# Modulation of the first block: which operand of the matrix product is stationary

**Profiler page.** One profiled execution on the slowest core, in us unless ns is written; L12 is line 12 of the kernel. 1 busy time (PEld: TensorE's weight loads), 2 busy tenths in 40 slices (PEclk: granted clock), 3 DMA queues, 4 the chain that ended last, 5 costly groups with the idle time before them and its releaser, 6 DMA issues.

```text
span 1480.5 us, 19532 instructions; the slowest of 8 cores (1445.1 to 1480.5 us)
## 1 busy us (share of the span) xinstructions
PE 1283.7 (87%) x7713; PEld 1159.1 (78%) x7713; DVE 899.6 (61%) x1320; ACT 510.8 (34%) x822; POOL 637.1 (43%) x326
## 2 busy tenths in 40 slices
PE   5899999789889988889969799989699898767777
PEld 1578889689889988879958689989598765567777
DVE  1577998133576668711122786645797653489984
ACT  1453111055435443411202464121610534344444
POOL 1142534434335433634644355666766400234443
PEclk8999999888899999988877799999699956889999
DMA  9946789554543554267767352432014600245564
GB/s 276 316 158 218 264 258 324 170 163 151 189 141 120 172 162 148 99 214 218 262 207 269 102 178 90 149 133 73 28 43 145 223 1 30 86 148 189 189 211 131
DMA packets 105402, 245.98 MB, mean 166 GB/s; under 512 B 9056, under 2 KB 50848, under 8 KB 100064
## 3 DMA queue, kind: packets, MB, share of 16 engines
q1 hardware_dynamic: 70832, 170.22, 36.4%
q10 hardware_dynamic: 34480, 74.53, 14.5%
HBM read 202.11 MB, written 42.60 MB: 165 GB/s over the span
## 4 chain that ended last, share of the span: by engine, by line
PE 52%; DVE 23%; DMA 10%; ACT 6%; issue 4%; POOL 2%; SPq 1%; ACTq 1%; DVEq 0%; POOLq 0%
PE pb L482 30%; DMA w_raw<-in_wall 4%; DVE f_cv L2242 3%; PE g L2559 2%; DVE r_lo L2029 2%; PE g L2435 2%; DMA mod_raw<-in_modt 2%; PE g L2363 1%; PE g L2302 1%; PE g L2634 1%; PE pb L2589 1%; DMA svt<-vt_d 1%; PE pb L2590 1%; PE pb L2705 1%; DMA vc<-proj_d 1%
## 5 line engine op out<-in xcount | busy, mean ns | idle before, releaser
L482 PE MATMUL pb<-xh,w_hi 128*128 128x320 f32 (+2 forms) x1112 | 378.6, 340 | 13.2 <-POOL xl L898 5.6
L482 PE MATMUL pb<-xh,w_lo 128*128 128x320 f32 (+2 forms) x1112 | 368.6, 331 | 0.0
L482 PE MATMUL pb<-xl,w_hi 128*128 128x320 f32 (+2 forms) x1112 | 367.9, 331 | 0.0
L812 POOL TENSOR_TENSOR w_hi<-w_raw,one 128x1024 fp32r<-128x1024 f32 x78 | 177.7, 2279 | 428.4 <-PE pb L482 338.4
L482 PEld LDWEIGHTS pb<-xh,w_hi 128*128 128x128 f32 x1112 | 221.6, 199 | 29.2 <-issue 7.1
L482 PEld LDWEIGHTS pb<-xh,w_lo 128*128 128x128 f32 x1112 | 221.8, 199 | 9.0 <-issue 0.4
L482 PEld LDWEIGHTS pb<-xl,w_hi 128*128 128x128 f32 x1112 | 220.7, 198 | 8.5
L815 POOL TENSOR_TENSOR w_lo<-w_raw,w_hi 128x1024 fp32r<-128x1024 f32 x78 | 216.9, 2780 | 6.1
L904 POOL TENSOR_TENSOR r_lo<-r_raw,r_hi 128x1024 fp32r<-128x1024 f32 x42 | 105.2, 2507 | 212.3 <-ACT r_hi L1362 212.3
L2589 PE MATMUL g<-ffn_hl,r_hi 128*128 128x260 f32 (+1 forms) x352 | 93.2, 299 | 39.4 <-DVE r_lo L2029 39.4
L2589 PEld LDWEIGHTS g<-ffn_hl,r_hi 128*128 128x128 f32 x352 | 70.3, 200 | 43.0 <-issue 41.7
(11 more groups left out here) (401 smaller groups left out, 2677.0 us busy)
## 6 DMA issues: line engine op xcount, KB each, us to landing
w_raw<-in_wall SPq DMA_DIRECT2D x86, 512.0 KB, 3.9
r_raw<-in_ring SPq DMA_DIRECT2D x84, 512.0 KB, 4.8
mod_later<-in_modw SPq DMA_DIRECT2D x28, 1024.0 KB, 9.9
proj_d<-stage ACTq DMA_DIRECT2D x40, 320.0 KB, 3.0
mod_raw<-in_modt SPq DMA_DIRECT2D x8, 1024.0 KB, 16.6
w_raw<-in_wall ACTq DMA_DIRECT2D x15, 512.0 KB, 8.5
svt<-vt_d ACTq DMA_DIRECT2D x14, 512.0 KB, 6.7
vc<-proj_d SPq DMA_DIRECT2D x10, 512.0 KB, 6.9
```

Of the source, the lines that this page charges most:

```text
L482: mm = pe.matmul(pb[bank][:, 0:n], w[:, b, wc:wc + P], x[:, k, tokens], start=(count == 0), stop=(count == total - 1))
L812: nc.gpsimd.tensor_tensor(w_hi[:, b, :], w_raw[:, b, :], one[:, 0:1].to_broadcast([P, 1024]), ALU.mult).then_inc(w_high, 1)
```

**Starting point.**

| | us |
|---|---|
| measured time, median of 3 | 1489.67 |
| the three times | 1485.67, 1489.67, 1489.9 |
| span of the profiled execution, slowest core | 1480.5 |
| spans of the 8 cores | 1445.1 to 1480.5 |
| TensorE busy | 1283.7 (87%) |
| VectorE busy | 899.6 (61%) |
| ScalarE busy | 510.8 (34%) |
| GpSimd busy | 637.1 (43%) |

**Reference program.**

```python
shift_x, scale_x, gate_x = jnp.split(jax.nn.silu(c) @ w_mod[l] + b_mod[l], 3, axis=-1)
shift_c, scale_c, gate_c = jnp.split(jax.nn.silu(c_ctx) @ w_mod[l] + b_mod[l], 3, axis=-1)
hc = rmsnorm(ctx, norm_g[l]) * (1.0 + scale_c) + shift_c
hx = rmsnorm(x, norm_g[l]) * (1.0 + scale_x) + shift_x
# projections of hc and hx by w_in, gated linear attention, pooling, output,
# then the second block: neighbourhood attention, gating, convolution, FFN
```

**Patch.** The two operands of the modulation's products change places: a 128x128 block of the weights is now stationary and the two conditions move, so each product gives two columns of 128 values in PSUM directly. The ScalarE copies, the transposes and the buffer `mod_row` are gone. The columns of the groups lie in four PSUM banks in turn (`mod_part`), and from group 4 on TensorE waits until VectorE has read group p - 4.

```diff
+        def mod_part(k, part):
+
+            bank = pb[k % 2][:, :] if k % 4 < 2 else g[:, 2 + k % 4, :]
+            return bank[:, 2 * part:2 * part + 2]
...
-            def mod_rows(p):
-
-                act.wait_ge(gemv, p + 1)
-                if p >= 2:
-                    act.wait_ge(mod_cols, p - 1)
-                act.activation(mod_row[:, p % 2, :], g[0:2, 4 + p % 2, 0:2 * P], ACT.Copy).then_inc(cond_ready, 1)
...
-            mod_rows(0)
-            mod_rows(1)
             act.wait_ge(x_in, 16)
             for t in range(KT):
                 start_squares(0, t)
-            mod_rows(2)
-            mod_rows(3)
             act.wait_ge(gain_ready, 1)
             start_root_of(0)
-            mod_rows(4)
-            mod_rows(5)
-            for k in range(3):
-                start_high(0, k)
-            mod_rows(6)
-            start_high(0, 3)
-            mod_rows(7)
-            for k in range(4, KT):
+            for k in range(KT):
                 start_high(0, k)
...
             def start_mods(k):
 
-                dve.wait_ge(mod_cols, k + 1)
+                dve.wait_ge(gemv, k + 1)
                 bm, ng = COL["b_mod"] + k, COL["norm_g"] + k
-                nc.vector.tensor_scalar(shift[:, :, k], pb[k % 2][:, 0:2], col[:, bm:bm + 1], None,
+                nc.vector.tensor_scalar(shift[:, :, k], mod_part(k, 0), col[:, bm:bm + 1], None,
                                         ALU.add).then_inc(gain_ready, 1)
-                nc.vector.tensor_scalar(gain[:, :, k], pb[k % 2][:, 2:4], scale_b[:, k:k + 1],
+                nc.vector.tensor_scalar(gain[:, :, k], mod_part(k, 1), scale_b[:, k:k + 1],
                                         col[:, ng:ng + 1], ALU.add, ALU.mult).then_inc(gain_ready, 1)
...
-            dve.wait_ge(cond_ready, 10)
+            dve.wait_ge(cond_ready, 2)
...
             def start_gemv(p):
 
                 pe.wait_ge(mod_in[p % 4], 16 * (p // 4) + 16)
-                if p >= 2:
-                    pe.wait_ge(cond_ready, p)
-                for k in range(KT):
-                    mm = pe.matmul(g[0:2, 4 + p % 2, 0:2 * P], cc[:, k, :], mod_raw[:, p % 4, k, :],
-                                   start=(k == 0), stop=(k == KT - 1))
+                if p >= 4:
+                    pe.wait_ge(gain_ready, 2 * (p - 4) + 4)
+                for part in range(2):
+                    for k in range(KT):
+                        mm = pe.matmul(mod_part(p, part), mod_raw[:, p % 4, k, P * part:P * part + P], cc[:, k, :],
+                                       start=(k == 0), stop=(k == KT - 1))
                 mm.then_inc(gemv, 1)
-
-            def start_columns(p):
-
-                pe.wait_ge(cond_ready, p + 2)
-                if p >= 2:
-                    pe.wait_ge(gain_ready, 2 * p)
-                for part in range(2):
-                    mm = pe.transpose(pb[p % 2][:, 2 * part:2 * part + 2], mod_row[:, p % 2, P * part:P * part + P],
-                                      mat[0:2, 0, 0:2])
-                mm.then_inc(mod_cols, 1)
...
             for p in range(1, 8):
                 start_gemv(p)
-                start_columns(p - 1)
                 if p == 3:
                     start_mean(0)
-            start_columns(7)
             pe.wait_ge(gain_ready, 18)
```

More of the change, by code:

```diff
@@ L168, in build @@
         gemv = sem("gemv")
-        mod_cols = sem("mod_cols")
         mod_ctx = sem("mod_ctx")
@@ L180, in build @@
         xin, a = at("xin", [P, KT, TA], after_operand)
-        mod_row, _ = at("mod_row", [2, 2, 2 * P], a)
         stage_k, a = at("stage_k", [P, 2, TA], a)
```

**Estimate beforehand.** TensorE's half-clock groups bound the start: from 31.5 us, groups 35.5, mean 2, shift and gain 0.6 reach 69.6 us, 11.5 later; less 1.5 given back, about 10 us lost: 1499 us, range 1488 to 1504.

**Effect.** Slower: a run takes 1.0% more time than it did.

The changed kernel took 1507.96 us (median of 4, 1500.86 to 1521.58) against 1489.79 us for the kernel before (median of 4). The ratio is 1.0105, with a 95% interval of 1.0068 to 1.0141: 15.6 us slower, between 10.1 and 21.0 us.

What follows compares the result with a forecast made beforehand.

Steps and rivals of the forecast that it cites:

- The cost of a group: Modulation groups on TensorE: 32 records replace 16 matmuls, 7.1 us a group at half clock or 3.4 us at full clock.
- The clock: TensorE in the new modulation groups: with hardly any moving columns, it was expected to stay at 1.2 GHz.
- The start of the large products: First large matmul after five groups, mean, last shift and gain: near 69.6 us instead of 58.12 us, 11.5 us later.
- the path from the first large product to the end: Dense matmuls after the start: perhaps 1.5 us given back, the rest of the delay reaching the end, about 10 us lost.

**Why the prediction was right in kind and too low in size.**

**The main cause.** The changed kernel was 15.6 us slower (10.1 to 21.0 us), and the larger part of it, about 11 us, comes from the start: TensorE does the eight modulation groups at 1.2 GHz, 6.9 us each, and the first large product waits for them. It starts at 65.2 us instead of 54.0 us, mean of the 8 cores, and little behind it makes up for that. The rest, some 4 us, arises behind that start, and its cause is open. With half of the small products left out a group took 3.6 us, the start was at 52.9 us, and the loss was gone: ratio 0.9981 (0.9951 to 1.0012). The unchanged kernel with nothing but 13 us of useless wide products ahead of that start was slower by 0.54% on one chip and by 1.06% on another, 8 and 16 us; in the mean of its eight cores' spans it was 10.7 and 12.7 us slower.

**The cost of a group: right.** The prediction put a group of 32 records at 7.1 us at the half clock, from 0.22 us a record in a later stage. It took 6.9 us, 0.215 us a record. For the full clock it said 3.4 us, although 32 records of the 0.10 us that it read are 3.2 us; with wide products put between the small ones, a stretch at a granted clock of 1.00 showed 0.12 us a record, which gives an estimate of 3.9 us. Even with the clock the exchange would then have brought TensorE nothing, since a group took 3.62 us at the full clock before. A record with two stationary and 256 moving columns took 3.62 / 16 = 0.23 us there; the exchange halves that to 0.12 us, for a load of 128 columns with two moving, and doubles the number of records. The Trainium skill, page "TensorE: Matmul & The Clock Gate", section "LDWEIGHTS (loading the stationary operand)", says that a load is paid by its columns and not by the rows of the contraction. The trace agrees roughly: at the full clock the two transposes of the kernel before, with 128 stationary columns on 2 partitions, took 0.10 us a record, and the new products on 128 partitions 0.12 us.

**The clock: right.** The prediction read from a later stage, where TensorE was busy all the time at a granted clock of 0.50 and heavy with loads, that the new groups would stay at 1.2 GHz. The first large products show that they did: they followed each other every 0.43 us until 67.8 us and every 0.23 us after it, although TensorE had been busy since 8 us. A second sign came from the kernel before with 60 small records put ahead of its last group: they began at a granted clock of 1.00, which was 0.50 two microseconds later, and the next group took 5.87 us instead of 3.61 us. With 64 wide records there the clock held and that group took 3.62 us. The same page of the Trainium skill, section "What's actually happening", calls the half rate the default that activity releases; here the small products, from 8 to 65 us without a break, did not release it, and the first large products did.

**The start of the large products: right in its difference, by luck, since two errors cancelled.** The prediction counted from 31.53 us, when the weights of the fourth group landed on the slowest core, and came to 69.6 us against 58.12 us, 11.5 us later. The measured start was 65.1 us on the slowest core: TensorE reached that group at 28.7 us and did not wait, since its weights were there by then. But 58.12 us was itself the latest of the 8 cores; the others started at 52.5 to 54.5 us. The mean difference was 11.2 us.

**The step that failed: the path from the first large product to the end.** The prediction took 1.5 us off the delay there, for copies removed and weights that arrive meanwhile, and put any further loss at nothing ("the rest should reach the end"). So it forecast 10 us, 1499 us in all, at most 1504 us. The changed kernel shows nothing given back: it lost 15.6 us with a start 11.2 us later, so about 4 us were added behind the start instead. A repeat on another chip lost 15 us with a start 11.5 us later. The kernel before with nothing but a delay of 12 to 14 us ahead of the large products lost 8, 20 and 16 us in the slowest core, but 10.7, 11.6 and 12.7 us in the mean of its eight cores, so there the delay reached the end much as the prediction said; what it missed belongs to the changed kernel. The range was also too narrow: it left hardly room for such a spread between runs.

**What stays open.** The cause of the 4 us. By the time of the slowest core alone they could be chance, since 11.2 us lies inside the interval of the measured loss. The mean span of the eight cores speaks for an effect: the changed kernel was 16.5 us slower (12.4 to 20.6) and the delay in wide products 10.7 us (7.7 to 13.7) on the same chip, a difference of 5.8 us (1.4 to 10.2). It is not the removed copies, the new banks or the new order of ScalarE's work, which all stay when half of the products are left out; that kernel was 0.1 us slower (-2.0 to 2.1). Nor is it that all cores now start the large products at nearly the same time: on that chip they did so within 2.4 us of each other in the changed kernel and within 2.5 us in the one with the delay.

The clock is a candidate. The granted clock of the first dense stage, between 80 and 230 us, was lower in both profiles of the changed kernel: 0.89 to 0.95 on all eight cores in one, 0.81 on two of eight in the other, against 1.00 on all eight before. Stretches at 0.81 that begin within 12 us of the first large product stand in these two profiles and in that of the changed kernel with wide products between the small ones (from 106 us on two cores). In the five profiles of the other kernels, the two kinds of delay among them, the first such stretch begins at 333 us or later. The delay made of small products had its row of them for 11 us only, so it does not test a row of 55 us. These are eight profiles, no experiment moved this clock by itself, and no run shows that the lower clock makes up the 4 us. The Trainium skill, page "TensorE: Matmul & The Clock Gate", section "Seeing it yourself", tells of a limiter that takes a whole die to 13/16 of the clock once three of its cores run dense matmuls. The size agrees with the 0.81 here; the die does not, since in the repeat cores 0 and 1 were at 0.81 from 74 us while cores 2 and 3 of their die ran at 1.00.

**What to carry to other kernels.**

Before exchanging the stationary and the moving operand of a thin product, count both sides: moving columns times records before, loaded columns times records after, each at the clock that they will run at. Here a row of products with two moving columns ran at 1.2 GHz from 8 to 65 us, and 60 such records in a stage at 2.4 GHz left the group behind them at 1.2 GHz, 5.87 us instead of 3.61 us. And read the critical start on all cores before doing a sum: the slowest core's was 4 us later than the others' for a reason, a transfer, that had nothing to do with the change.

**What was not expected of the hardware.**

- Four wide products with 256 moving columns in each group of small ones did not raise the clock for good. A group took 10.96 us, the large products started at 95.3 to 99.3 us, and the kernel was 2.8% slower than before; only two of the eight cores had the full clock within the groups, for 3.4 us behind a product with 512 moving columns.
- The granted clock in the profile reads 1.00 from the start to its first recorded change, here until near 68 us, while loads with a median of 333 ns, against 188 ns at the full clock, show the half clock. Durations of one kind of instruction at both clocks are the safer reading at the start of a kernel.
- Between 80 and 230 us a core at a granted clock of 0.81 did 684 TensorE records and one at 1.00 did 770, in the same run of the same kernel.
- One and the same kernel, the delay in wide products, had a ratio to the kernel before of 1.0054 on one chip and 1.0106 on another, each with an interval of 0.36% to either side. In the time of the slowest core, differences of 4 us in 1490 us were not to be had with the runs made here; the mean span of the eight cores gave 10.7 and 12.7 us for this kernel.
